# First layer's gate columns of the modulation matrix moved from the first stage into attention, all gates kept as rows

**Profiler page.** How to read it: one execution, slowest core, us unless ns; L and a number is a source line. 1 busy time by engine, 2 the same in 40 slices (tenths; PEclk the granted TensorE clock), 3 DMA queues, 4 the chain that set the end, 5 groups by cost and what they waited for, 6 DMA issues and landing times.

```text
span 1374.6 us, 20431 instructions; the slowest of 8 cores (1360.0 to 1374.6 us)
## 1 busy us (share of the span) xinstructions
PE 947.1 (69%) x6514; PEld 448.9 (33%) x6514; DVE 921.0 (67%) x1468; ACT 872.4 (63%) x1301; POOL 122.8 (9%) x123
## 2 busy tenths in 40 slices
PE   0358977587686758878888759976665557741795
PEld 0233433343333324444443324432222222210332
DVE  3364768888788623546463447745899989998675
ACT  4477769698796715565656534436888887794232
POOL 0100010101001050111000100001122220010000
PEclk9968999799897679999999969988878788885798
DMA  9990030303003073757120668731111110002767
GB/s 287 288 215 5 11 33 5 40 1 36 9 5 36 1 121 41 78 89 78 44 32 1 163 148 244 223 120 15 20 20 20 19 14 7 5 0 78 252 210 241
DMA packets 109881, 111.82 MB, mean 81 GB/s; under 512 B 68896, under 2 KB 87504, under 8 KB 108880
## 3 DMA queue, kind: packets, MB, share of 16 engines
q1 hardware_dynamic: 34816, 83.24, 18.8%
q0 software_dynamic: 74960, 27.27, 17.8%
HBM read 108.89 MB, written 25.19 MB: 98 GB/s over the span
## 4 chain that ended last, share of the span: by engine, by line
PE 28%; DVE 25%; issue 17%; ACT 15%; DMA 11%; POOLq 1%; DVEq 1%; SPq 1%; ACTq 1%; POOL 0%
DVE phase L1228 10%; DVE phase L1220 8%; PE psum L759 7%; PE psum L571 6%; PE psum L849 5%; DMA phase<-w_mod 4%; DVE phase L1231 3%; PE psum L629 3%; DMA y_all<-phase 3%; ACT persist L927 1%; ACT phase L1187 1%; ACT phase L1028 1%; DVE persist L1220 1%; DMA o_k<-phase 1%; ACT phase L917 1%
## 5 line engine op out<-in xcount | busy, mean ns | idle before, releaser
L571 PE MATMUL psum<-persist 128*128 128x512 bf16 x1280 | 332.9, 415 | 136.3 <-ACT phase L1172 104.1
L1220 DVE TENSOR_TENSOR phase<-psum,phase 128x512 f32<-128x512 f32 (+3 forms) x224 | 153.7, 704 | 167.9 <-ACT phase L1108 64.1
L571 PEld LDWEIGHTS psum<-persist 128*128 128x128 bf16 x1280 | 130.3, 105 | 318.0 <-issue 203.9
L759 PE MATMUL psum<-persist 128*128 128x512 bf16 x640 | 157.6, 396 | 34.2 <-POOLq L1780 11.1
L849 PE MATMUL psum<-phase,persist 128*128 128x512 bf16 x640 | 154.6, 397 | 26.5 <-DVE phase L1220 26.5
L917 ACT ACTIVATE phase<-phase 128x1024 bf16<-128x1024 f32 x60 | 63.3, 1054 | 134.0 <-DVE phase L1220 127.6
L1220 DVE TENSOR_TENSOR phase<-phase 128x1024 bf16<-128x1024 f32 (+5 forms) x76 | 109.4, 1448 | 31.6 <-ACT phase L1187 25.1
L1228 DVE SCALAR_TENSOR_TENSOR phase<-phase,psum 128x128 f32<-128x128 f32 x304 | 105.2, 346 | 37.5 <-PE psum L665 6.4
L1228 DVE SCALAR_TENSOR_TENSOR phase<-psum,persist,phase 128x256 bf16<-128x256 f32 (+2 forms) x128 | 106.7, 877 | 22.6 <-ACT phase L1145 12.7
L1228 DVE SCALAR_TENSOR_TENSOR phase<-phase 128x512 bf16<-128x512 f32 (+3 forms) x84 | 96.7, 1182 | 18.7 <-ACT phase L1164 14.4
L1093 ACT ACTIVATE phase<-phase 128x768 bf16<-128x768 f32 (+1 forms) x64 | 50.1, 789 | 79.5 <-DVE phase L1220 79.4
(11 more groups left out here) (141 smaller groups left out, 1394.5 us busy)
## 6 DMA issues: line engine op xcount, KB each, us to landing
phase<-xall SPq DMA_DIRECT2D x20, 1024.0 KB, 16.8
phase<-w_mod SPq DMA_DIRECT2D x12, 1024.0 KB, 16.8
xres<-phase SPq DMA_DIRECT2D x10, 1024.0 KB, 7.9
phase<-xres SPq DMA_DIRECT2D x10, 1024.0 KB, 6.8
y_all<-phase SPq DMA_DIRECT2D x10, 1024.0 KB, 8.3
persist<-w_in_e POOLq DMA_DIRECT2D x32, 256.0 KB, 8.9
persist<-w_mod POOLq DMA_DIRECT2D x12, 512.0 KB, 7.4
phase<-pm SPq DMA_DIRECT2D x4, 1280.0 KB, 8.7
```

What stands on the lines that cost most here:

```text
L571: ins = pe.matmul(out, lhsT=w[:, k, c0:c0 + n], rhs=rhs_of(k), start=k == 0, stop=k == 7)
L759: ins = pe.matmul(bk, lhsT=w[:, k, c0:c0 + 128], rhs=hT_all[:, k, t0:t0 + 512], start=k == 0, stop=k == 7)
L1220: return dve.tensor_tensor(out=out, in0=in0, in1=in1, op=op)
```

**Old kernel.**

| | us |
|---|---|
| time, 3 runs | 1373.6, 1375.62, 1384.87; median 1375.62 |
| span of the profiled execution (core 1, the slowest) | 1374.6 |
| spans of the 8 cores in it | 1360.0 to 1374.6 |
| PE / DVE / ACT / POOL busy | 947.1 / 921.0 / 872.4 / 122.8 |
| start of `hgrn` on PE, core 1 | 103.9 |
| start of attention on PE, core 1 | 496.6 |
| start of the first `out` stage on PE, core 1 | 812.3 |

**Reference program.**

```python
def adaln(cond, w_mod, b_mod):
    m = (jax.nn.silu(cond) @ w_mod + b_mod)[:, None, :]   # 1024 -> 3 * 1024
    return jnp.split(m, 3, axis=-1)                       # shift, scale, gate

for l in range(2):
    sh, sc, gt = adaln(cond, w_mod[l], b_mod[l])
    h = rmsnorm(x, norm_gain[l]) * (1 + sc) + sh
    x = x + gt * mixer_l(h)      # layer 0: HGRN2 and attention; layer 1: RG-LRU
y = rmsnorm(x, final_gain)
```

**Patch.** The two W steps of the gate leave the first stage, and with them `screp`, the load of the bias rows, the sums on DVE and the 1 MB store of the spread gate. Attention has 16 M chunks instead of 12: first the four of layer 0's gate, then the twelve of layer 1, at the ends of steps 1, 3, 4, 6, 7, 9, 10, 12, 13, 15, 16, 18, 19, 21, 22 and 24. The 8 chunks that make gates have the condition stationary (2 columns) and 256 weight columns moving, so that the result is two rows; SP loads their bias rows ahead and writes the sums to `gscr`, with two buffers. MT is gone. `load_gate` reads both layers' gates with one load that repeats 2048 numbers for 128 partitions.

```diff
-    PRE_STEPS = [("W", 0, 0), ("X", 0), ("W", 0, 1), ("X", 1), ("W", 0, 2), ("X", 2), ("W", 0, 3), ("W", 0, 4), ("X", 3), ("W", 0, 5)]
-    PRE_STEPS += [("X", n) for n in range(4, 10)]
+    PRE_STEPS = [("W", 0, 0), ("X", 0), ("W", 0, 1), ("X", 1), ("W", 0, 2), ("X", 2), ("W", 0, 3)]
+    PRE_STEPS += [("X", n) for n in range(3, 10)]
...
+    AT_MOD = [(0, 2048 + 256 * m) for m in range(4)] + [(1, 256 * m) for m in range(12)]
+    AT_MOD_STEPS = [1, 3, 4, 6, 7, 9, 10, 12, 13, 15, 16, 18, 19, 21, 22, 24]
+    AT_GATES = [i for i, (l, c0) in enumerate(AT_MOD) if c0 >= 2048]
...
-        for i in range(12):
-            out[2 + 2 * i] = (out[2 + 2 * i][0], out[2 + 2 * i][1] + [("M", i)])
-        out[25] = (out[25][0], out[25][1] + [("MT", 0)])
+        for i, n in enumerate(AT_MOD_STEPS):
+            out[n] = (out[n][0], out[n][1] + [("M", i)])
...
-        src = gscr if l == 0 else gscr1.rearrange("c n -> (c n)").unsqueeze(0).to_broadcast([128, 2048])
+        src = gscr[l].rearrange("c n -> (c n)").unsqueeze(0).to_broadcast([128, 2048])
...
+                    if x[1] in AT_GATES:
                         for k in range(8):
-                            ins = pe.matmul(bk[:, 2 * jj:2 * jj + 2], lhsT=L.wm[x[1] % 2][:, k, 128 * jj:128 * (jj + 1)], rhs=L.silub[:, k, :], start=k == 0, stop=k == 7)
+                            ins = pe.matmul(bk[0:2, 0:256], lhsT=L.silub[:, k, :], rhs=wm[:, k, :], start=k == 0, stop=k == 7)
...
+                    if i in AT_GATES:
+                        slot = AT_GATES.index(i) % 2
+                        q.wait_ge(*sg[f"gate_row{slot}"].at(i))
+                        tt(L.grow[slot][0:2, :], bk[0:2, 0:256], L.grow[slot][0:2, :], ALU.add).then_inc(*sg["at_taken_dve"].up(x))
...
             modulation(0, 1, 2)
             weights(0)
-            modulation(3, 4, 5, 6)
+            modulation(3, 4, 5, 6, 7, 8)
             cached(2)
-            modulation(7, 8)
+            modulation(9, 10)
             weights(1)
-            modulation(9, 10, 11)
+            modulation(11, 12, 13, 14, 15)
             cached(3)
...
-            sp.dma_start(out=L.rowt, in_=rows[:, 0:1024]).then_inc(*sg["rowt"].up(0, 16))
...
-            for c in range(2):
-                q.wait_ge(*sg["gate_bc"].at((0, 5, c)))
-            sp.dma_start(out=gscr, in_=L.gate_bc.rearrange("p c n -> p (c n)")).then_inc(*sg["gscr"].up(0, 16))
-            q.wait_ge(*sg["gscr"].at(0))
...
+            gate_row(0)
+            gate_row(1)
+            table(0)
+            table(1)
+            for g in range(4):
+                gate_out(g)
+                gate_row(g + 2)
+            table(2)
+            for g in range(4, 8):
+                gate_out(g)
+                if g + 2 < 8:
+                    gate_row(g + 2)
+            table(3)
```

More of the change, by code:

```diff
@@ L242, in lay @@
             L.silub = LA.bf16(16).rearrange("p (k c) -> p k c", c=2)
-            L.mrow = LA.f32(128)
+            L.grow = [L.stage[0][:, 256 * n:256 * (n + 1)] for n in range(2)]
             L.wm = [yT_all[:, 6 + n, 0:2048].rearrange("p (k n) -> p k n", k=8) for n in range(2)]
@@ L588, in W @@
                 q.wait_ge(*sg["wm_act"].at((l, cb)))
[L589 to L598, removed]
-                    for c in range(2):
[L600 to L604, removed]
+                for jj in range(4):
+                    j = cb * 4 + jj
+                    if j >= 2:
+                        q.wait_ge(*sg["fm"].at((l, j - 2)))
+                    for k in range(8):
+                        ins = pe.matmul(banks[2 + j % 2][:, 0:2], lhsT=w[:, k, jj * 128:(jj + 1) * 128], rhs=L.silub[:, k, :], start=k == 0, stop=k == 7)
+                    ins.then_inc(*sg["mod_mm"].up((l, j)))
             for x in PRE_STEPS:
@@ L739, in X @@
                     q.wait_ge(*sg[f"wmod{x[1] % 2}"].at(x[1]))
-                    for jj in range(2):
+                    wm = L.wm[x[1] % 2]
+                    if x[1] in AT_GATES:
                         for k in range(8):
-                            ins = pe.matmul(bk[:, 2 * jj:2 * jj + 2], lhsT=L.wm[x[1] % 2][:, k, 128 * jj:128 * (jj + 1)], rhs=L.silub[:, k, :], start=k == 0, stop=k == 7)
+                            ins = pe.matmul(bk[0:2, 0:256], lhsT=L.silub[:, k, :], rhs=wm[:, k, :], start=k == 0, stop=k == 7)
+                    else:
+                        for jj in range(2):
+                            for k in range(8):
+                                ins = pe.matmul(bk[:, 2 * jj:2 * jj + 2], lhsT=wm[:, k, 128 * jj:128 * (jj + 1)], rhs=L.silub[:, k, :], start=k == 0, stop=k == 7)
                     ins.then_inc(*sg["at_x"].up(x))
[L744 to L747, removed]
                     return
@@ L1080, in X @@
                     n = 4 * x[1] + x[2]
+                    if n == 0:
+                        for slot in range(2):
+                            q.wait_ge(*sg[f"gate_out{slot}"].at(AT_GATES[6 + slot]))
                     if n >= 2:
@@ L1294, in pre @@
                 jp = x[1]
-                if jp == 4:
+                if jp == 3:
                     take(*made)
@@ L1725, in attn @@
             q.wait_ge(*sg["at_y"].at(14))
+            for slot in range(2):
+                q.wait_ge(*sg[f"gate_out{slot}"].at(AT_GATES[2 + slot]))
             load_gate(pool, 0)
@@ L1824, in attn, with table @@
         def attn(p, L):
-            for hp in range(4):
+            def table(hp):
                 if hp >= 2:
@@ L1828, in attn, with gate_row, gate_out @@
                 sp.dma_start(out=L.bias[hp % 2], in_=pm[:, hp * 2560:(hp + 1) * 2560].rearrange("p (h q) -> p h q", h=2)).then_inc(*sg[f"bias{hp % 2}"].up(hp, 16))
[L1829 to L1832, removed]
+            def gate_row(g):
+                i = AT_GATES[g]
+                l, c0 = AT_MOD[i]
+                if g >= 2:
+                    q.wait_ge(*sg[f"gate_out{g % 2}"].at(AT_GATES[g - 2]))
+                sp.dma_start(out=L.grow[g % 2][0:2, :], in_=rows[0:2, 1024 * l + c0 - 2048:1024 * l + c0 - 1792]).then_inc(*sg[f"gate_row{g % 2}"].up(i, 16))
+            def gate_out(g):
+                i = AT_GATES[g]
+                l, c0 = AT_MOD[i]
+                q.wait_ge(*sg["at_taken_dve"].at(("M", i)))
+                sp.dma_start(out=gscr[l, :, c0 - 2048:c0 - 1792], in_=L.grow[g % 2][0:2, :]).then_inc(*sg[f"gate_out{g % 2}"].up(i, 16))
+            gate_row(0)
[11 more added lines that the diff above has]
+            table(3)
             for n in range(8):
```

56 lines of the change are left out of this document (18 added, 38 removed).

**Outcome.**

| | before | after |
|---|---|---|
| time, median of 20 runs, us | 1377.46 | 1369.63 |
| lowest to highest | 1370.95 to 1384.87 | 1362.58 to 1375.69 |
| profiled execution: time; span of its slowest core | 1375.62; 1374.6 | 1374.9; 1373.4 |
| start of `hgrn` / attention / first `out` on PE, mean of 8 cores | 103.6 / 494.1 / 809.0 | 89.1 / 479.3 / 805.0 |
| attention, from its first product to the first of `out` | 314.9 | 325.7 |

What follows compares the result with a forecast made beforehand. The prediction took DMA to bound the first stage and PE, in fixed order, to be fullest in attention. It summed -14.2 + 9.1 + 4.0 = -1.1 us to 1374.5 us, range 1361 to 1384.

Steps and rivals of the forecast that it cites:

- First stage, forecast -14.2: First stage: with 5.8 million bytes less DMA, `hgrn` starts at 89.7 instead of 103.9, 14.2 us earlier.
- When the stage ends: End of the first stage: ACT ends near 85.5, POOL's weights land last at 89.7; bounds 85.7 and 95.
- second rival: First stage: weights not last, as q0 gets through earlier while q1 is empty; `hgrn` at 85.7, total 1370.5; chance 0.16.
- The 11.4 us for 3840 packets: First stage: q0's small packets left at 76.3 drain alone at 2016 in 6 us, taking 11.4 us more.
- The 0.059 us for a 256 B packet: First stage: engine time per small q0 packet, used in the sum that lands the last token tile X9 at 76.3.
- The wait at M11, forecast +9.1: Attention: M11's load, behind weights(1) on POOL's queue, lands late and PE waits 9.1 us; near 6 to near 10.
- The rival "costs nothing": Attention: the late load costs nothing, as weights land faster or later steps catch up; 1365.4 us, chance 0.22.
- M3, forecast to land 3 us before its use: Attention: M3, behind weights(0), lands near 565 and is due in step 6 at 568.
- Recovery and clock cancel: Attention behind M11's wait: time won back (0 to 3 us) cancels 2.9 us lost at PE's lower clock, ±3.
- The added M work, forecast +4.0: Attention: 4.9 us more PE work for gate chunks, of which about 4.0 shows at 83% busy; bound 0 to 4.9.
- my likeliest case: Whole kernel: first stage -14, attention +13, giving 1374.5 us, alone 1370 to 1378; chance 0.45.
- Of what was to show it: Signs: 5.8 MB less DMA, `hgrn` near 90 waiting for w_in_e, M11 wait of 6 to 10 us, lower clock, attention +13.

Runs made afterwards that it cites:

- f3_xin4: The changed kernel with a fourth token buffer in the first stage, so X5 doesn't wait for tile 5: 1373.55 us, 0.9917 of the kernel before.
- e0_after: The changed kernel itself, run again beside its variants on one chip: 1366.96 us, 0.9927 of the kernel before.
- e3_reorder: The changed kernel with POOL issuing the loads of M11 and M12 ahead of weights(1): 1361.69 us, 0.9877 of the kernel before.
- f4_reorder_xin4: The changed kernel with a fourth token buffer and M11 and M12 issued ahead of weights(1): 1363.03 us, 0.9847 of the kernel before.
- group 3: One chip, before 1380.41 us: first stage alone 0.9881, that with M9 ahead of weights(1) 0.9869, whole change with M11, M12 ahead 0.9859, its gate products doubled 0.9870.
- e2_attn_only: The changed attention behind the first stage of the kernel before, its gate still made but unused: 1385.44 us, 1.0053 of the kernel before.
- f1_reorder: The changed kernel with M11 and M12 issued ahead of weights(1), on another chip: 1364.55 us, 0.9866 of the kernel before.
- group 1: Runs on one chip, before 1377.23 us: the change, its first stage alone, its attention alone, and the change with M11 and M12 ahead of weights(1).
- group 2: Runs on another chip, before 1382.74 us: M11 and M12 ahead of weights(1), that with gate products doubled, a fourth token buffer, and both edits together.
- e1_first_only: The changed first stage with attention as before, layer 0's gate not computed: 1361.49 us, 0.9879 of the kernel before.

**Why the prediction was right or wrong, point by point.**

**First stage, forecast -14.2: right in size, wrong in which end is last.** Measured: -14.5 in `hgrn`'s start (means of the profiled pair), -15.1 on one chip, -16.7 (14 to 19) by time. The bytes, the cast of W3, POOL's issue, X5's issue and the packet sharing came as worked out. Two terms under "When the stage ends" were off, and hid each other, so that `hgrn` started at 89.1 against a forecast of 89.7 is in part luck. The weights were to land at 89.7; their last packets went before 86 on every core and before 84 on core 7, since q0 began right after 50 and not at 54, and since 256 B packets alone ran at 479 per us on core 7 and not 336. ACT was to end at 85.5 and ended at 87.3 on core 7 and 88.3 to 89.5 elsewhere. Some of that is adding up: the pieces that the forecast lists behind X9 at 76.3 (4 x 0.77, two tiles of 1.35, 1.7, and 4 x 0.77 again) make 86.9 and not 85.5. So the packets behaved as in the second rival, but ACT ended late enough that its 85.7 did not come. The 11.4 us for 3840 packets was taken from one stretch of one core; the same stretch, 92 to 98, has 283 to 399 packets per us over the eight cores before the change. The 0.059 us for a 256 B packet comes from a stretch that also has 1 KB packets (706 for 0.32 MB); the pure stretch after has 0.045 (21.1% over 448), which would have moved X9 by 0.2 us. f3_xin4 shows how near the ends lie: 4.6 us below ACT stands POOL's drain.

A caution on the packets: those of the Trainium skill ("DMA: Bandwidth & Descriptors", Queues, rings and completion order) are groups of several descriptors, drained whole before an engine switches queues. The 446 to 448 and 712 to 706 count pieces of one row. They show that the two queues shared piece for piece here, and don't test how many pieces a packet of the skill's holds.

**The wait at M11, forecast +9.1: right in place and mechanism, at the upper end in size.** It stood on all 16 cores of the two profiled executions of this kernel, behind weights(1), 8.0 to 9.6 us in one and 3.7 to 9.2 in the other. In time it costs 6.9 us (e0_after to e3_reorder), and 9.7 where the same edit was made on another chip (f3_xin4 to f4_reorder_xin4). I had put the lower bound "near 6" by a landing of 11.7 us and taken one core's 15.0; half way would have been nearer. The rival "costs nothing" is refuted: the order of the loads alone, changed so that this wait goes, shortens the run, and without a late load the order gains nothing (group 3).

**M3, forecast to land 3 us before its use: a small miss that the forecast had listed as a sign of being wrong.** M3 stands behind weights(0) and waits in the same way, on some cores only: one core of the profiled run of after (1.3 us), four of e2_attn_only (0.5 to 2.2), four of f1_reorder (1.2 to 3.6), four of f3_xin4 (0.3 to 2.7). No run moved M3 ahead of weights(0).

**Recovery and clock cancel: borne out.** The granted clock falls to 0.69 behind the wait and stays at 1.00 without it, and the first 8 products behind the wait take 1.7 us longer (3.60 to 1.89); still attention loses 6.6 us for a mean wait of 6.3 in group 1, and 6.9 for 7.3 in group 2.

The Trainium skill ("TensorE: Matmul & The Clock Gate", HAM oscillation) has DMA waits leave a burst slow at its start. The trace agrees in the clock (0.69). The 2.9 us that the forecast worked out for it (the earlier trace rows give 2.8: 40 products at the pace of the 24 would take 8.9) do not show in the time, where 0.3 us at most are left beyond the wait.

**The added M work, forecast +4.0: wrong, the largest miss.** PE's part was priced right: 1.03 us for a chunk's 8 products, 0.9 with the overlap. The step that failed is "PE is busy 83% of the time here, so about 4 of it shows". In the medians of group 3's cores the chunks cost 0.0 us against the same queue order and 1.5 against the old one. By time e3_reorder and e1_first_only differ by -0.3 us, known to some 3 us, which leaves little room for 4.0. In e2_attn_only the waits alone account for the 7.5 us of attention. Doubling the chunks showed a third to a half of 7.0 us in the traces. A busy share is not the share of added work that comes out at the end: PE here waits for DVE and ACT between the steps, as just behind M9 before the change:

```profile
643.68 0.27 PE L727 MATMUL psum<-persist,phase 128*128 128x128 bf16 x2 [1.77 <-ACT phase L1077]
```

I argue, without a run for it, that a chunk at the end of a step partly lies in such a wait.

**The sum.** -16.7 + 6.9 + 0 to 1.5 = -9.8 to -8.3 us, and the 20 runs show -9.0. The forecast of -1.1 was 8 us too high: 2.5 from the first stage, 2.2 from the wait, 2.5 to 4 from the work. All three errors have one sign, as I took the dearer of two readings each time, so the forecast said almost no change where there is one clear of noise, and the wide range held it. On the scale of the table the median of 1369.63 lies in the range of 1361 to 1384, just below the "1370 to 1378" of my likeliest case, and within 1% of no change. The kernel before was also shown slower by 20 runs (1377.46) than by three (1375.62), which would have moved the forecast to 1376.

**Of what was to show it:** the bytes, the wait of 6 to 10 us on w_mod some 10 us after weights(1), and the lower clock behind it came; of the starts, `hgrn` at 89.1 came, but without a wait for w_in_e; attention was longer by 10.8 us in the profiled pair, and not by 13.

**The gate's load** from a repeated source, on POOL's queue behind a 1 MB weight load, took

```profile
phase<-gscr POOLq DMA_DIRECT2D x1, 1024.0 KB, 14.6
```

and not the 5.0 us of the earlier trace rows. The repeated source is not the reason: the layer-0 gate took about as long before, unrepeated and in the same place in the queue, while layer 1's, on SP's queue, takes 4.8 after.

```profile
phase<-gscr POOLq DMA_DIRECT2D x1, 1024.0 KB, 14.2
```

It had some 48 us, and nothing waited.

**What to carry to other kernels.**

When a step with its load moves onto a shared in-order queue, write down for each load what stands ahead of it there and when its user is due; here two lines of issue order held 7 of the 17 us that the move had gained. Work added to a fairly busy engine is not priced by that engine's busy share: its bounds are nothing and all of it, and the trace of one run with the work doubled tells where between. Where a stage has several ends a few microseconds apart, take each with its own range of rates, over all cores; the one that is last may change without the time changing.

**What the runs showed of the hardware.**

- A queue of 256 B packets alone does not have one rate: 336 per us in the earlier trace rows, 283 to 399 in the same stretch over the cores, 479 on core 7 after, with a share of 132% of the 16 engines' time. The largest landing time for the same 4 pieces went from 46.1 to 30.0 us.
- POOL's drain lasts until about its own software loads have landed: 33 us in f3_xin4, where the next stage needs those weights anyway, and 14 us in after, between `hgrn` and attention, where the load is for the second head pair and attention starts with the first (chain of core 7):

```profile
466.17 14.09 POOLq L1766
...
480.50 1.86 PE psum L750 x4
```

  PE idles for 12.10 us of these, as before the change (11.08 in the earlier trace rows). No run moved these loads ahead.
- Cores mostly go in pairs with spans 12 to 14 us apart, and which of a pair is slower changes: 1362.5 and 1348.9, 1351.7 and 1365.7, 1359.1 and 1345.8, 1344.2 and 1356.5 in e0_after. The time of a run is that of the slowest core, so this sits on top of every median here. Its cause was not looked for.
